# A three-block transformer kernel: first weights in three loads, convolution after the last block, exponents side by side, and 256-column inputs from each layer's thirteenth block

## The diff under test

The first unit of the second block's input layer is loaded in three transfers of 128 columns, each with a semaphore of its own, and its first two weight parts are made before the last expert's result is scattered. From item 12 of each of the four input layers the matmuls read a plain normalised input of 256 columns in X_HI and X_LO, which VectorE and ScalarE make during items 3 to 11; VectorE's row scaling of these blocks falls away. The exponents of both heads of a pair stand together. The convolution's second chunk and what follows move behind the layer's last block, and the output layer of the third block reads U_HI and U_LO, whose high parts of the convolution chunks and of the last attention chunk ScalarE makes.

```diff
+PLAIN_AT = 12
+NORM_AT = 3
+FIRST_AT = 14
+def plain(units, it):
+    return it["b"] - units[0]["items"][0]["b"] >= PLAIN_AT
 # SyncE
-            load_dense(in2, inp["w_in_2"][0])
+            sp.wait_ge(S(used_by[0]), used_by[1])
+            for it in first["items"]:
+                c = it["col"]
+                sp.dma_start(slot(first["u"], KD, first["w"])[:, :, c:c + P],
+                             view[:, :, first["c0"] + c:first["c0"] + c + P]).then_inc(S(plan.splits[it["s"]]["landed"]), 16)
+            load_dense(in2[1:], inp["w_in_2"][0])
 # TensorE
+                def src(it):
+                    if not plain(units, it):
+                        return U_HI, U_LO
+                    pe.wait_ge(S("x_split"), whole)
+                    return X_HI, X_LO
-                dense(out3[l], OUT3_ORDER)
+                dense(out3[l], OUT3_ORDER, (U_HI[:, :, 0:T], U_LO[:, :, 0:T]))
 # ScalarE
+            def plain_high(i, shift):
+                if NORM_AT <= i < NORM_AT + KD:
+                    c = i - NORM_AT
+                    normed[0] += 1
+                    act.wait_ge(S("u_normed"), normed[0])
+                    mark(act.activation(X_HI[:, c, :], H[:, c, :], ACT.Identity, bias=shift[:, c:c + 1]), "plain_high")
-            act.wait_ge(S("unit_used"), pe0 + EXPERTS * EXP_UNITS)
+            act.wait_ge(S("unit_used"), pe0 + EXPERTS * EXP_UNITS - 5)
+            high_parts(starts["in2"] + 1)
+            result(EXPERTS - 1)
             high_parts(starts["in2"] + 3)
                     turned_out(n + 2 * c)
-                    if more:
-                        exp(n + 2 * c + 2)
                     blocks(1)
                     between(2 * c)
                     turned_out(n + 2 * c + 1)
+                    blocks(1)
                     if more:
+                        exp(n + 2 * c + 2)
                         exp(n + 2 * c + 3)
-                    blocks(1)
 # VectorE
+            def plain_input(i, s_col, shift):
+                c = i - NORM_AT
+                if 0 <= c < KD:
+                    mark(stt(H[:, c, :], X[:, c, :], col(s_col, c), R[:, 0:T], ALU.mult, ALU.mult), "u_normed")
+                if 1 <= c <= KD:
+                    normed[0] += 1
+                    waits("plain_high", normed[0])
+                    mark(stt(X_LO[:, c - 1, :], H[:, c - 1, :], shift[:, c - 1:c], X_HI[:, c - 1, :].bitcast(F32),
+                             ALU.add, ALU.subtract), "x_split")
-            low_parts(starts["in2"] + 3)
+            low_parts(starts["in2"] + 2)
             waits("scattered", EXPERTS + 1)
             for i in range(KD + 2):
                 ...
+                if i == 0:
+                    low_parts(starts["in2"] + 3)
                         if "flip" not in it:
-                            scale_rows(it)
+                            if not plain(units, it):
+                                scale_rows(it)
                             low_parts(it["s"] + HI)
+                        plain_input(i, s_col, shift)
-                    if h == 7:
-                        taps(2)
-                        gate(1, CB, 20)
-                        gate(1, CS, 28)
-                split(CAT3, 4)
-                split(CAT3, 5)
+                gate(1, CB, 20)
+                gate(1, CS, 28, "chunk")
+                low_chunk(4)
+                taps(2)
+                ...
```

More of the change, by code:

```diff
@@ L168, in split, with dense @@
         return len(self.splits) - 1
-    def dense(self, cols, kinds, turned=(), after=lambda i: None, flips=(), spare=(), order=None):
+    def dense(self, cols, kinds, turned=(), after=lambda i: None, flips=(), spare=(), order=None, pieces_of=None):
         pieces = []
@@ L183, in dense @@
         for n, k, inside in [pieces[i] for i in order or range(len(pieces))]:
-            u = self.unit()
+            first = pieces_of if not units else None
+            u = self.unit(0 if first else 1)
             todo = [(n, which) for which in kinds(n)] if inside else \
@@ L188, in dense @@
             parts = [self.split(u, i * P, k * P) for i in range(k)]
+            for i, s in enumerate(parts if first else ()):
+                self.splits[s]["landed"] = f"{first}{i}"
             assert not inside or parts[0] % 2 == 0
@@ L247, in build @@
     assert EXP_UNITS % SLOTS_ALL == 0
-    in2 = plan.dense(4608, lambda n: ["lat"], flips=[(FLIP_AT, "v"), (21, "vs")], spare=(6, 7))
+    in2 = plan.dense(4608, lambda n: ["lat"], flips=[(FLIP_AT, "v"), (21, "vs")], spare=(6, 7), pieces_of="in2_first")
     proj2 = []
@@ L408, in build @@
             [w_raw[:, 0:UNIT], ar(4 * K1, UNIT), ar(20 * K1, UNIT), ar(23 * K1, UNIT)]
-        QA2 = ar(2 * K1, 4, T)
-        KA2 = ar(3 * K1, 4, T)
+        QA2 = ar(22 * K1, 4, T)
+        KA2 = ar(18 * K1, 4, T)
         VA = ar(23 * K1 + 8, NT, 512)
@@ L554, in _ @@
                 load_expert(i)
-            load_dense(in2, inp["w_in_2"][0])
+            first = in2[0]
+            used_by = plan.used[plan.before[first["u"]]]
+            sp.wait_ge(S(used_by[0]), used_by[1])
+            view = inp["w_in_2"][0].rearrange("(k p) n -> p k n", p=P)
+            for it in first["items"]:
[3 more added lines that the diff above has]
+            load_dense(in2[1:], inp["w_in_2"][0])
             pa = inp["w_proj_attn_2"][0].rearrange("(k p) n -> p k n", p=P)
@@ L682, in dense_blocks, with dense @@
                         yield
-            def dense(units, order=range(KD)):
-                for _ in dense_blocks(units, lambda it: (X_HI, X_LO), split_input(), order=order):
+            def dense(units, order=range(KD), x=(X_HI, X_LO)):
+                for _ in dense_blocks(units, lambda it: x, split_input(), order=order):
                     pass
@@ L720, in each @@
                         column_sums(two)
-                return dense_blocks(units, lambda it: (U_HI, U_LO), raise_input(), ready="u_split", each=each)
+                whole = split_input() + KD
+                def src(it):
[3 more added lines that the diff above has]
+                    return X_HI, X_LO
+                return dense_blocks(units, src, raise_input(), ready="u_split", each=each)
             norms = [0]
@@ L1106, in high_parts @@
                     c = plan.splits[s]
-                    act.wait_ge(w_ready[plan.where[c["u"]]], plan.ready[c["u"]])
+                    if "landed" in c:
+                        act.wait_ge(S(c["landed"]), 16)
+                    else:
+                        act.wait_ge(w_ready[plan.where[c["u"]]], plan.ready[c["u"]])
                     if s >= HI:
@@ L1133, in evacuate_scaled, with evacuate_row @@
                                     bias=TMP[:, it["b"] % 3, at:at + 1]), "evacuated")
+            def evacuate_row(units, it, dst, func=ACT.Identity, scale=1.0):
+                if plain(units, it):
+                    evacuate(it, dst, func, scale)
+                else:
+                    evacuate_scaled(it, dst, func, scale)
+            normed = [0]
+            def plain_high(i, shift):
[4 more added lines that the diff above has]
+                    mark(act.activation(X_HI[:, c, :], H[:, c, :], ACT.Identity, bias=shift[:, c:c + 1]), "plain_high")
             def raise_x(s_col, c, name, value):
@@ L1274, in _, with gate @@
                                     ACT.Copy), "pgt_out")
-            with act.Fori(0, EXPERTS) as e:
+            def gate(e):
                 act.wait_ge(S("unit_used"), e * EXP_UNITS + (pe0 + 8))
@@ L1279, in _, with result @@
                 act.activation(SIL, ps[:, 0:2, 0:FJ // 2], ACT.Silu).then_inc(S("sil"), 1)
+            def result(e):
                 act.wait_ge(S("unit_used"), e * EXP_UNITS + (pe0 + EXP_UNITS))
@@ L1282, in _ @@
                 act.activation(YE, ps[:, 4, 0:T], ACT.Copy).then_inc(S("ye"), 1)
+            with act.Fori(0, EXPERTS - 1) as e:
+                gate(e)
+                result(e)
+            gate(EXPERTS - 1)
             group[0] = "out2"
-            act.wait_ge(S("unit_used"), pe0 + EXPERTS * EXP_UNITS)
+            act.wait_ge(S("unit_used"), pe0 + EXPERTS * EXP_UNITS - 5)
+            high_parts(starts["in2"] + 1)
+            result(EXPERTS - 1)
+            high_parts(starts["in2"] + 3)
+            for c in range(KD):
+                raise_x(S_IN2, c, "x_new", c + 1)
+            act.preload_act_table(ACT.Sqrt)
             act.dma_start(WS, inp["w_sgu"]).then_inc(S("sgu_in"), 16)
@@ L1289, in _ @@
             act.dma_start(BS, inp["b_sgu"]).then_inc(S("sgu_in"), 16)
[L1290 to L1293, removed]
             roots(True, in2)
@@ L1302, in in2_out @@
             def in2_out():
-                for it in [it for g in in2 for it in g["items"]]:
+                for i, it in enumerate([it for g in in2 for it in g["items"]]):
                     n = it.get("n")
@@ L1307, in in2_out @@
                     elif n < 4:
-                        evacuate_scaled(it, QA2[:, n, :], scale=0.125)
```

(119 more changed lines are left out.)

## The computation

```python
def second_block(x, ...):                       # one layer
    h = rmsnorm(x, g_mix) * (1 + scale1) + shift1
    q, k, v, u, vs, ga, gb = split(h @ w_in)                # 1024 -> 4608
    y_attn = attention(q, k, v) @ w_proj_attn               # 8 heads of 64, causal
    y_sgu = spatial_gating(gelu(u), gelu(vs), ...) @ w_proj_sgu
    x = x + gate1 * ((sigmoid(ga) * y_attn + sigmoid(gb) * y_sgu) @ w_out)
    h = rmsnorm(x, g_ffn) * (1 + scale2) + shift2
    x = x + gate2 * (square(relu(h @ w_ff1)) @ w_ff2)       # 1024 -> 4096 -> 1024
    return rmsnorm(x, g_final)

def third_block(x, ...):                        # two layers
    for l in range(2):
        h = rms_norm(x, pre_norm_g[l]) * (1 + scale) + shift
        q, k, v, g_att, u, b_gate, c_gate, g_conv = split(h @ w_in[l])   # 1024 -> 4096
        att = attention_with_bias(q, k, v) * silu(g_att)
        cnv = b_gate * short_conv(c_gate * u, conv_w[l]) * silu(g_conv)
        mix = concat([att, cnv]) @ w_out[l]
        x = x + gate * rms_norm(mix, post_norm_g[l])
```

## Baseline

| | before |
|---|---|
| median of 3 runs | 2343.17 us (2339.92 to 2350.2) |
| the profiled execution | 2345.14 us, span 2342.9 us |
| TensorE busy | 1818.3 us (78%) |
| VectorE busy | 733.9 us (31%) |
| ScalarE busy | 543.6 us (23%) |
| chain that ended last, by engine | DMA 51%, TensorE 36%, VectorE 7%, ScalarE 3% |
| 1880 to 1990 us: TensorE, VectorE, ScalarE busy | 110.00, 84.06, 68.26 us |
| 2090 to 2180 us: the same | 84.26, 71.42, 57.62 us |
| 2180 to 2260 us: the same | 73.78, 60.18, 55.66 us |
| 2260 to 2343 us: the same | 66.57, 61.17, 37.90 us |

### One profiled run, no edit

One profiled execution on the slowest core, in us unless ns is written; L12 is line 12 of the kernel. 1 busy time (PEld: TensorE's weight loads), 2 busy tenths in 40 slices (PEclk: granted clock), 3 DMA queues, 4 the chain that ended last, 5 costly groups with the idle time before them and its releaser, 6 DMA issues.

```text
span 2342.9 us, 33320 instructions
## 1 busy us (share of the span) xinstructions
PE 1818.3 (78%) x14666; PEld 1111.6 (47%) x14666; DVE 733.9 (31%) x1170; ACT 543.6 (23%) x858; POOL 54.3 (2%) x70
## 2 busy tenths in 40 slices
PE   5999887667667667766766676667699999999897
PEld 3897663211221122122112212211488899998896
DVE  4325640000000000000000000001475686578777
ACT  3430131000000000000000000000376465465573
POOL 0005000000000000000000000000000000000000
PEclk7998988655775665567567656665899999999998
DMA  9856499999999999999999999999843455654441
GB/s 365 277 199 265 181 371 388 425 425 425 425 426 426 425 425 426 426 425 425 426 425 426 425 425 425 426 425 426 320 162 127 154 180 189 199 181 143 153 136 64
DMA packets 153202, 760.59 MB, mean 325 GB/s; under 512 B 9719, under 2 KB 96503, under 8 KB 99480
## 3 DMA queue, kind: packets, MB, share of 16 engines
q1 hardware_dynamic: 149448, 754.07, 80.4%
q10 hardware_dynamic: 3664, 5.24, 0.9%
HBM read 756.13 MB, written 3.14 MB: 324 GB/s over the span
## 4 chain that ended last, share of the span: by engine, by line
DMA 51%; PE 36%; DVE 7%; ACT 3%; issue 1%; SPq 0%; DVEq 0%; ACTq 0%
DMA ring<-in_w_exp_down 18%; DMA ring<-in_w_exp_up 16%; DMA ring<-in_w_exp_gate 15%; PE ps L677 14%; PE ps L933 4%; PE ps L1069 4%; PE ps L628 3%; PE ps L595 2%; DVE ring_lo L1465 2%; PE ps L819 1%; PE ps L947 1%; PE ps L1051 1%; DMA ring<-in_w_ada 1%; ACT w_hi L1110 1%; PE ps L671 1%
## 5 line engine op out<-in xcount | busy, mean ns | idle before, releaser
L933 PE MATMUL ps<-ring,arena 128*32 128x352 f32 x2048 | 323.6, 781 | 104.0 <-DMA ring<-in_w_exp_up 55.0
L1465 DVE TENSOR_TENSOR ring_lo<-ring,w_hi 128x1024 fp32r<-128x1024 f32 x220 | 267.7, 1221 | 142.7 <-ACT w_hi L1110 141.7
L677 PE MATMUL ps<-u_hi,w_hi 128*128 128x258 f32 x960 | 275.5, 287 | 1.3 <-DVE ring_lo L1465 1.1
L933 PE MATMUL ps<-arena 128*32 128x352 f32 x1536 | 209.1, 684 | 85.1 <-DMA arena<-in_w_exp_gate 44.8
L677 PE MATMUL ps<-u_hi,ring_lo 128*128 128x258 f32 x960 | 271.2, 282 | 0.0
L677 PE MATMUL ps<-u_lo,w_hi 128*128 128x258 f32 x960 | 271.0, 282 | 0.0
L1110 ACT ACTIVATE w_hi<-ring 128x1024 fp32r<-128x1024 f32 x220 | 230.6, 1052 | 104.5 <-DMA ring<-in_w_in 48.8
L1810 DVE TENSOR_TENSOR arena<-arena,ps 128x704 f32<-128x704 f32 x15 | 13.3, 888 | 758.3 <-PE ps L933 758.3
L933 PEld LDWEIGHTS ps<-ring,arena 128*32 128x32 f32 x2048 | 75.1, 156 | 349.9 <-DMA ring<-in_w_exp_up 130.7
L947 PE MATMUL ps<-ring,arena 128*32 128x256 f32 x1536 | 122.2, 462 | 122.1 <-DMA ring<-in_w_exp_down 122.1
L1282 ACT ACTIVATE arena<-ps 128x256 f32<-128x256 f32 x16 | 6.1, 384 | 809.6 <-PE ps L947 809.6
(11 more groups left out here) (267 smaller groups left out, 2295.2 us busy)
## 6 DMA issues: line engine op xcount, KB each, us to landing
ring<-in_w_exp_down SPq DMA_DIRECT2D x64, 1536.0 KB, 26.2
ring<-in_w_exp_gate SPq DMA_DIRECT2D x64, 1408.0 KB, 23.5
ring<-in_w_exp_up SPq DMA_DIRECT2D x64, 1408.0 KB, 24.4
ring<-in_w_ada SPq DMA_DIRECT2D x48, 1536.0 KB, 9.2
arena<-in_w_exp_gate SPq DMA_DIRECT2D x48, 1408.0 KB, 23.3
arena<-in_w_exp_up SPq DMA_DIRECT2D x48, 1408.0 KB, 25.1
ring<-in_w_in SPq DMA_DIRECT2D x38, 1536.0 KB, 7.1
arena<-in_w_exp_down SPq DMA_DIRECT2D x32, 1536.0 KB, 24.8
```

What stands on the lines that cost most here:

```text
L677: m = pe.matmul(ps[:, bank, 0:a.shape[-1]], w, a, start=(k == 0 and j == 0), stop=(k == KD - 1 and j == 2))
L933: m = pe.matmul(ps[32 * j:32 * j + 32, 2 * (k // 8) + i, 0:FJ // 2], XCUR[:, k % 8, :], SLOT[s][:, at:at + FJ // 2], start=(k % 8 == 0), s ...
L1465: tt(slot(c["u"], KD, c["w"], of=ring_lo)[:, :, at], slot(c["u"], KD, c["w"])[:, :, at], w_hi[:, s % HI, :, :].bitcast(F32), ALU.subtract) ...
```

## Measured

Change in run time: +0.97%.

The kernel after takes 2366.56 us (median of 7 runs, 2362.39 to 2375.84), the kernel before beside it 2345.37 us (7 runs, 2339.92 to 2352.82). The ratio is 1.0097, with a 95% interval of 1.0076 to 1.0117: about 1% slower, 21 us. The profiled execution after took 2372.39 us, its span is 2370.3 us.

What follows compares the result with a forecast made beforehand. After the unchanged experts, TensorE was taken as nearly always busy, held up by VectorE at layers' starts. The terms -2.5 - 7 - 5 - 4 + 10 gave -8.5 us, so 2334.5 us, range 2319 to 2347.

Steps and rivals of the forecast that it cites:

- the size of that wait: Attention layers and ff1: TensorE stands for the plain input, 5 us in each of three and 2 us, 17 us; cost 10.
- the prediction's worse case of 2352 us: 256 columns gain only 3 us, stalls cost the full 17, small transfers give nothing: +9 us; chance of slower 0.11.
- The slack of 7 us: Attention layers and ff1: about 7 of the 17 us of TensorE's standing taken to be slack later in these layers.
- The first weights in pieces: Second block's start: two splits done early, only the third follows the landing; TensorE starts 2 to 3 us sooner, 2.5 taken.
- The convolution behind the last block: Output layers' starts: TensorE waits 3.7 us at the longest behind the convolution work on VectorE; two such starts give 5 us.
- the exponents together: Waits for turned probabilities, 6.0 us in all, should mostly go, with the row scaling gone too; 4 us taken.
- 256 columns: Some 84 blocks of 24 matmuls become plain: 14 us if all 7 ns a matmul are gained; 7 us taken.

## Looking back

### Why the prediction was wrong

Forecast were 2334.5 us and 8.5 us gained; measured were 2366.56 us and 21 us lost. The main cause is one: TensorE stands still in front of the thirteenth block of each of the four layers, 10.0, 6.8, 9.9 and 9.8 us, 36.4 us together, for the plain 256-column input. Behind each wait TensorE ran for a few us at a granted clock of 1.2 GHz, which cost another 7.6 us. With the plain input alone undone the kernel took 2330.06 us, 17 us less than before.

- **The step that failed** was the size of that wait: "TensorE may stand for 5 us in each of three attention layers and 2 us in ff1: 17 us, of which I take about 7 to be slack later". The mechanism was seen and priced at 10 us net, and it cost 44: 36.4 us of waiting and 7.6 us of lower clock. Even the 17 us without slack, on which the prediction's worse case of 2352 us rested, are less than half of the waiting. The estimate took the time at which VectorE finishes the twelfth item in the kernel before and set the new operations behind it. It did not ask what the new operations do to the items before: ScalarE rounds the normalised chunk ahead of its next weight, VectorE normalises it behind the current weight, and so each item became a ring through both engines. An item took 3.15 us instead of 2.27 us, a block of TensorE takes 2.89 us, and VectorE, which scales each layer's first block when TensorE is at its fifth, no longer caught up. With the plain input's steps put ahead of the weight's low part, the same work in another order, the item took 2.26 us and the kernel 2339.32 us. What then remained of the wait, 3.7 us in each attention layer and 1.0 us in ff1, has the kind and about the size that the prediction had in mind.
- **The slack of 7 us** does not show. Waits that could have given it (the values' 6.0 us and others) were taken away by other parts of the same change, and had been counted as their gain. What came behind the waits was the opposite of slack, the lower clock: the two blocks behind the first wait took 8.09 us instead of 5.67 us.
- **The first weights in pieces** were to let TensorE start 2 to 3 us sooner, and did: it waits 3.9 us before the layer's first matmul instead of 8.2 us. Of these 4.3 us, 1.7 went back, as ScalarE takes up the first piece's rounding ahead of the last expert's result and TensorE waits 2.2 us for that instead of 0.5 us. The net is 2.6 us against 2.5 forecast.
- **The convolution behind the last block and the exponents together** were put at 5 and 4 us. With the pieces, and without the plain input, the gain was 17 us (interval 11 to 25) against the forecast sum of 11.5: right in direction, and within the interval. The tables that ScalarE loads after 1690 us went from 36 to 26, 1.283 us each. TensorE's wait for values went from 6.0 us to under 1 us. The waits ahead of the third block's output layers went from 7.4 to 2.3 us in the changed kernel. The single shares of these parts were not measured apart; nor was that of VectorE's steps that apply the final norm of the block before to x itself: in two of the attention layers the change moves them from the sixth item to the fifteenth, and the sum had no term for this.
- **256 columns** were put at 7 us. Five blocks in a row took 14.58 us before and 14.33 us after in the second block's input layer, 0.05 us a block; for 84 blocks that makes about 4 us. ff2's pace (113.4 ns a matmul), from which the 7 us were halved, does not hold for these layers, where by the same stretches a 256-column matmul takes 119.4 ns and a 258-column one took 121.5 ns.

The gains of 17 and 4 us against a loss of 44 us make 23 us; measured are 21 us with an interval of 18 to 27.

The page "Trainium Architecture — The Big Picture" of the Trainium skill, section "Inside one NeuronCore", says that each engine has its own instruction stream and that engines meet only through semaphores. The traces agree: here two such streams held each other up, VectorE by 0.80 us in an item of ff1 and ScalarE by 1.29 us in one of the third block, with nothing wrong in either one alone.

### What to carry to other kernels

When work is added to two engines that already hand tiles to each other, write down each engine's order for one item and look for a ring: if A's step for the next item stands behind B's step for this one, and B's behind A's, the item takes the sum of the steps, however idle both engines are. Compare that sum with the bottleneck's time per item, above all where the two engines start a layer late and have to catch up. Here the order alone gave back 27 us, and a later first reader on top of it took away the waits that were left: put first on each engine what the other one waits for, and let a buffer's first reader come some items after its last writer.

### What the runs showed of the hardware

The pace of 256-column matmuls at a granted clock of 1.00 (2.4 GHz) is not one number. ff2 ran 620 of them in 70 us (112.9 ns each) in the kernels before and after and in the one without the plain input, and 597 in 70 us (117.3 ns) in two kernels that differ from the one after in a few lines: in one VectorE's steps of the plain input come ahead of the weight's low part, in the other the plain input is read from the seventeenth block on. Its code was the same in all. With both of these edits together it took 117.8 ns (768 in 90.47 us). What sets it was not tried.

A stall of TensorE costs more than its length when the granted clock falls in it. In the kernel after it stood idle for 6.8 to 10.0 us four times, and each time it resumed at 0.50 (1.2 GHz). With only VectorE's order changed it stood for 3.7 us three times: the clock stayed at 1.00 in the second block (5.67 us for the next two blocks) and fell to 0.50 in both layers of the third (7.19 and 7.39 us). What made the difference between these three was not tried.

ScalarE's change of tables costs about its load and no more here. From the chain of waits of the kernel before, an activation and the load behind it, then a load and the activation behind it:

```profile
1727.08 0.49 ACT arena L1349
1727.58 1.28 ACT L1341
...
1730.94 1.28 ACT L1132
1732.24 0.51 ACT arena L1132
```

The first load starts 0.01 us after the activation ahead of it ends, and the last activation starts 0.02 us after the second load ends. The page "ScalarE: Activation LUTs" of the Trainium skill, section "What ACT_TABLE_LOAD costs", puts a switch at about 1283 ns for the load and 1380 ns for a drain. The load agrees to the nanosecond (1283 ns each); a drain of that length is not in these rows, so the ten loads saved are worth about 13 us of ScalarE, an estimate from the 1283 ns, and not twice that.
